# Recurrence scores as 32-key strips in TensorE's column groups

**Profiler page.** The page is one execution under the profiler, slowest core; times in us unless marked ns, Lnnn a source line. Parts: engine busy times, 40 slices in busy tenths (PEclk is TensorE's granted clock), DMA queues, the critical chain, the costliest instruction groups (busy, mean ns, idle before and its releaser), DMA issues.

```text
span 1815.7 us, 28871 instructions
## 1 busy us (share of the span) xinstructions
PE 1749.9 (96%) x12252; PEld 1664.8 (92%) x12252; DVE 1028.5 (57%) x1233; ACT 785.5 (43%) x938; POOL 263.9 (15%) x151
## 2 busy tenths in 40 slices
PE   7999999999999989999999999899999999999998
PEld 6999988999986889999989999899898869899997
DVE  5454355768688554444354443658595874645433
ACT  5353344323366445442354432443323763544423
POOL 0112000032225001110011110000404240012100
PEclk9999999999999999999999999999999999999998
DMA  4444433544444434454435444344535363344432
GB/s 148 150 152 141 160 119 116 151 132 120 138 147 151 143 100 156 139 162 139 158 99 159 141 156 145 97 139 128 157 117 155 122 186 117 96 159 139 161 140 75
DMA packets 237468, 250.12 MB, mean 138 GB/s; under 512 B 6921, under 2 KB 221649, under 8 KB 237383
## 3 DMA queue, kind: packets, MB, share of 16 engines
q1 hardware_dynamic: 199264, 230.18, 39.8%
q10 hardware_dynamic: 38118, 18.72, 3.7%
HBM read 228.36 MB, written 20.52 MB: 137 GB/s over the span
## 4 chain that ended last, share of the span: by engine, by line
PE 90%; DVE 5%; ACT 2%; issue 2%; DMA 1%; ACTq 0%; SPq 0%; DVEq 0%
PE PS L1571 26%; PE PS L1573 25%; PE PS L1572 25%; PE PS L1674 3%; PE PS L1591 2%; PE PS L1806 1%; DMA ssm_sample<-SIN 1%; DVE ACC L1296 1%; DVE ST L1465 1%; PE PS L1795 1%; PE PS L1681 0%; PE PS L1927 0%; DVE MS L1207 0%; PE PS L1636 0%; ACT WH L676 0%
## 5 line engine op out<-in xcount | busy, mean ns | idle before, releaser
L1076 DVE TENSOR_TENSOR WL<-RAW,WH 128x2048 fp32r<-128x2048 f32 x200 | 467.0, 2335 | 432.0 <-ACT WH L676 431.7
L1571 PE MATMUL PS<-XH,WH 128*128 128x320 f32 x2144 | 681.9, 318 | 1.9 <-DVE GO L1374 1.8
L1573 PE MATMUL PS<-XH,WL 128*128 128x320 f32 x2144 | 665.5, 310 | 0.0
L1572 PE MATMUL PS<-XL,WH 128*128 128x320 f32 x2144 | 665.2, 310 | 0.0
L676 ACT ACTIVATE WH<-RAW 128x2048 fp32r<-128x2048 f32 x200 | 382.6, 1913 | 553.3 <-PE PS L1573 553.0
L1571 PEld LDWEIGHTS PS<-XH,WH 128*128 128x128 f32 x2144 | 405.3, 189 | 23.3 <-issue 16.7
L1572 PEld LDWEIGHTS PS<-XL,WH 128*128 128x128 f32 x2144 | 405.3, 189 | 3.5 <-issue 1.4
L1573 PEld LDWEIGHTS PS<-XH,WL 128*128 128x128 f32 x2144 | 405.0, 189 | 0.0
L1571 PE MATMUL PS<-HH,WH 128*128 (+1 forms) x1056 | 334.2, 317 | 5.0 <-ACT SQS L1026 3.6
L1572 PE MATMUL PS<-HL,WH 128*128 (+1 forms) x1056 | 329.0, 312 | 0.0
L1573 PE MATMUL PS<-HH,WL 128*128 (+1 forms) x1056 | 328.9, 311 | 0.0
(11 more groups left out here) (289 smaller groups left out, 1552.7 us busy)
## 6 DMA issues: line engine op xcount, KB each, us to landing
RAW<-w_in SPq DMA_DIRECT2D x52, 1024.0 KB, 5.3
RAW<-ffn_w_gate SPq DMA_DIRECT2D x44, 1024.0 KB, 5.3
RAW<-ffn_w_up SPq DMA_DIRECT2D x44, 1024.0 KB, 5.3
RAW<-ffn_w_down SPq DMA_DIRECT2D x44, 1024.0 KB, 4.9
RAW<-w_out SPq DMA_DIRECT2D x16, 1024.0 KB, 5.0
SIN<-state_ssm SPq DMA_DIRECT2D x16, 512.0 KB, 4.2
ssm_sample<-SIN SPq DMA_DIRECT2D x16, 512.0 KB, 4.8
SIN<-state_hgrn ACTq DMA_DIRECT2D x12, 512.0 KB, 4.4
```

Of the source, the lines that this page charges most:

```text
L1076: V.tensor_tensor(WL[:, slot, :], RAW[:, slot, :], WH[:, slot, :].bitcast(F32), ALU.subtract).then_inc(lo_ready.sem, 1)
L1571: pe.matmul(out, wh, hi, start=first, stop=False)
L1572: pe.matmul(out, wh, lo, start=False, stop=False)
L1573: return pe.matmul(out, wl, hi, start=False, stop=last_)
```

**Old kernel.**

- time, median of 3 runs: 1815.07 us (1814.64 to 1816.83)
- span of the profiled execution: 1815.7 us
- TensorE matmul busy: 1749.9 us (96%), 12,252 instructions
- TensorE weight load busy: 1664.8 us (92%)
- VectorE busy: 1028.5 us (57%)
- ScalarE busy: 785.5 us (43%)
- chain that ended last: TensorE 90%, VectorE 5%, ScalarE 2%, issue 2%, DMA 1%
- of it the score products (line 1674): 3%

**Reference program.**

```python
def step(S, inp):                       # one chunk of the recurrence
    qc, kc, vc, gc = inp
    b = jnp.cumsum(gc, axis=2)
    o_inter = jnp.einsum('bhtk,bhkv->bhtv', qc * jnp.exp(b), S)
    diff = b[:, :, :, None, :] - b[:, :, None, :, :]
    decay = jnp.where(tril, jnp.exp(jnp.where(tril, diff, 0.0)), 0.0)
    A = jnp.einsum('bhtk,bhsk,bhtsk->bhts', qc, kc, decay)
    o_intra = jnp.einsum('bhts,bhsv->bhtv', A, vc)
    b_last = b[:, :, -1:, :]
    S_new = jnp.exp(b_last[:, :, 0, :])[..., None] * S + jnp.einsum('bhsk,bhsv->bhkv', kc * jnp.exp(b_last - b), vc)
    return S_new, o_inter + o_intra
```

**Change tried.** Each 128x128 (or 64x64) product of a level becomes one product per strip of 32 keys, written to the 32 PSUM partitions of that strip, with only a part of the queries. At levels 0 to 5 that is four strips (two for the sample tile) with 32 queries each, at level 6 two strips with 32 queries, at level 7 two strips with 64. Waits, signals, banks and picks are as before.

```diff
+STRIPS = (*(tuple((j, 32 * j, 32) for j in range(4)) for _ in range(6)), ((0, 32, 32), (2, 96, 32)), ((0, 64, 64), (1, 64, 64)))
...
         def scores(l, g, i):
+
             b = 3 * (i % 2)
             lhs, rhs = (PROJ[g][1][:], PROJ[g][2][:]) if i == 0 else (W[:, i % 2], W[:, i % 2])
             for n, (t0, tn) in enumerate(TILES if i < 4 else TILES[:2]):
                 for h in range(HG):
-                    q = pe.matmul(PS[0:tn, b + n, h * tn:(h + 1) * tn], lhs[:, h, t0:t0 + tn], rhs[:, h, t0:t0 + tn],
-                                  start=True, stop=True)
+                    for j, c0, cn in STRIPS[i][:tn // 32]:
+                        q = pe.matmul(PS[32 * j:32 * j + 32, b + n, h * tn + c0:h * tn + c0 + cn],
+                                      lhs[:, h, t0 + 32 * j:t0 + 32 * j + 32], rhs[:, h, t0 + c0:t0 + c0 + cn], start=True, stop=True)
             q.then_inc(score_ready.sem, 1)
```

**Forecast.** The prediction took gapless TensorE to bound the recurrence, with VectorE limiting the gain: scores fall from 66.7 to 50 us, 16.6 us less, of which VectorE passes 11 us, giving 1804 us, 8 times in 10 between 1793 and 1824 us.

**Effect.** The kernel now needs 0.85% less time.

| | before | after |
|---|---|---|
| time, median of 4 runs each | 1814.86 us (1813.45 to 1816.83) | 1799.95 us (1798.65 to 1801.58) |
| ratio, 95% interval | | 0.9915 (0.9903 to 0.9927) |
| span of the profiled execution | 1815.7 us | 1798.9 us |
| TensorE matmul busy, instructions | 1749.9 us, 12,252 | 1713.7 us, 13,660 |
| VectorE busy | 1028.5 us | 1028.6 us |

A forecast was written before the change was run, and what follows sets the result against it.

The forecast's parts named there:

- TensorE has no gap in these stages before, so time taken from it counts at first: Recurrence stretches: TensorE's chain runs without gap through score products and projections; the products hold 66.7 us in 640 instructions.
- One short instruction costs 24.5 ns, as in an existing burst of strips with 128 moving columns, so the scores fall by 16.6 us: Score products: 2,048 short instructions at 24.5 ns take 50 us, 16.6 us less than 66.7 us; break-even 32.6 ns.
- the price of the nearest row: Existing burst over four column groups, 32 weight and 128 moving columns: 16 instructions in 0.64 us, starting 24.5 ns apart.
- Three quarters or more of the query columns: Score products: the share of query columns the change was said to drop, while instructions rise from 640 to 2,048.
- VectorE lets through 3.5 us in each first head group and 2 us in each second, 11 us in all: Recurrence stretches: VectorE's short waits, with a little lag to give away, pass only 11 us of the 16.6 us saved.
- a wait of 3.3 us for weights: First head group's stretch: VectorE waits 3.3 us for weights, besides 2.8 us for scores.
- Long bursts run at the rate of issue, 36 ns or more, and the kernel gets slower: Strongest opposing case: at 36 ns per instruction scores take 73 us and the kernel 1821 us; slower overall given 0.25.
- Later work passes the gain on: After the recurrence stretches: later work is bound by TensorE and should pass on the gain, 11 us in all.

**Why the prediction was right, and which of its terms were not.**

The forecast was 1804 us (1793 to 1824), faster with a chance of 0.62; measured were 1799.95 us, 14.9 us faster than 1814.86 us (ratio 0.9915, 0.9903 to 0.9927).

The main cause: a short product streams only the queries its level can pick, 32 columns (64 at the last level) in place of 128, and that takes 36.6 us of work from TensorE in the four recurrence stages (one per layer and head group, from the first score product to the first product of keys and values). With the 32-key strips kept but all queries streamed again, the kernel took 1815.38 us, as before (ratio 1.0005, 0.9995 to 1.0015). Only 13.4 us of the 36.6 us shorten these stages, since VectorE then sets their pace. (36.6 us is the fall of TensorE's busy time from 204.67 us to the 168.04 us of the run with VectorE's masked copies cut, where the same strips ran at a clock of 1.00. In the changed kernel itself the fall is 32.6 us. With neighbouring strips in the same column group it is 204.67 - 189.23 = 15.4 us, so the other 21.2 us need neighbours in different groups.)

- **TensorE has no gap in these stages before, so time taken from it counts at first.** Right. It was idle for 1.4 us of 206 us, and with 6 us per stage cut from VectorE's masked copies out of PSUM (the picks) the kernel before didn't move (1814.33 us, ratio 0.9993, 0.9984 to 1.0003).
- **One short instruction costs 24.5 ns, as in an existing burst of strips with 128 moving columns, so the scores fall by 16.6 us.** This term was mis-sized by more than two. That price belongs to the 128 columns: measured again with 128 columns it was 26.8 ns, and with 32 columns it is 10 ns in the four-strip levels. The scores as a whole cost 66.7 - 36.6 = 30.1 us and not 50, or 14.7 ns for each of 2,048 instructions; the levels with only two strips pay more (0.70 us for 32 instructions with 32 columns, 1.09 us with 64). The step that failed was to take the price of the nearest row as it stood, when its streaming time was the very thing that the change cuts. It didn't show in the time, by luck: 16.6 us and 36.6 us both lie above what VectorE lets through, and the forecast of 1804 us is made of that limit alone. ("Three quarters or more of the query columns" is also too much for the sample tile, 32 in place of 64, and for the last level, 64 in place of 128.)
- **VectorE lets through 3.5 us in each first head group and 2 us in each second, 11 us in all.** Right in kind and nearly in size: the stages shortened by 4.3, 1.2, 5.2 and 2.7 us, 13.4 us in all. VectorE's waits for scores, 2.8 us in the first stage and 0.9 us in the second, are gone, and its last weighting of keys and queries (W) ends 2.8, 0.95, 3.7 and 0.9 us sooner after the start of the four stages. The prediction also named a wait of 3.3 us for weights; it stayed at 3.3 us. The rest came at the end: what TensorE does after that weighting took 6.4 to 6.7 us before and takes 4.95 us in three stages, and in the fourth (1.2 us) a halved clock took 1.5 us back. With the picks cut the gap between the two kernels grew to 22.6 us. And when the same strips were ordered so that neighbours fell into one column group, TensorE had 17.2 us more to do in the stages and the kernel took 1800.51 us, the same time; the faster order saves 1.0 us in each of the two first-group stages, and the halved clock hides most of it in the sum.
- **Long bursts run at the rate of issue, 36 ns or more, and the kernel gets slower.** Didn't happen. Bursts of 80 held 10 ns on average. A stall in the middle of a burst appeared twice, 1.6 us each.
- **Later work passes the gain on.** Right: at the end of the last stage the changed kernel was 1374.95 - 1361.38 = 13.6 us ahead, and at the end of the span 16.8 us.

A list of waits doesn't say what each is worth. TensorE waited 9.7 us for ScalarE's copies and 7.8 us for VectorE's weighted keys and queries. With 6.4 us of the waits for ScalarE taken away, by moving the last turn of the values on TensorE, the kernel took 1802.61 us, no less than without, and the waits for VectorE grew to 14.5 us. From the first score product to the end of VectorE's last weighting it was 41.57, 44.02, 41.61 and 44.04 us, against 41.58, 44.05, 41.62 and 44.06 us without the move. VectorE is the engine without a gap from the first split of weights to the end of the tree, so a wait earlier in TensorE's queue is only an early share of the same delay. The page "TensorEngine Tiling (Array Packing)" of the Trainium skill, section "PSUM Bottleneck", warns that after a fourfold speedup of TensorE the copy out of PSUM may become the bottleneck. Here the engine that makes these copies did: VectorE is busy for 172.7 us in 192.6 us of stages, 50 us of it with the masked copies, and cutting more than half of that made the changed kernel 8.2 us faster (1791.75 us). TensorE's speedup was 66.7 / 30.1 = 2.2 in the score products.

What stays open: whether ScalarE's copies set the end once VectorE is relieved (1788.17 us with the last turn moved against 1791.75 us, with overlapping intervals), and what the two stalls of 1.6 us wait for. A 16 KB packet of the instruction queue (q8) landed as each began (439.43 to 440.54 us and 1323.59 to 1324.75 us), and the burst went on 1.5 and 1.3 us after its end. In the order with neighbours in one column group, where the burst of the second layer reaches that instruction later, the gap is 0.35 us and again ends 1.3 us after such a packet. This points at the loading of instructions, of which the change has 1,408 more matmuls, but no run tested it. The stalls cost these stages nothing: the last weighting ends 44.05 and 44.06 us after their start with them, and 44.02 and 43.99 us in that other order.

**What to carry to other kernels.**

Streaming fewer moving columns is what makes a strip cheap; strips with all columns took as long as the whole products. Price a smaller instruction from a row with the same number of moving columns, or say that the price is an upper bound. Before cutting work on the busy engine, look at how long its partner waits for it: VectorE's waits for scores, 2.8 us and 0.9 us in the first two stages, told nearly how much sooner it could end. The sum of its work alone, 172.7 us under 204.7 us of TensorE, would have left room for 32 us, more than twice what came.

**What the runs showed of the hardware that was not expected.**

The matmul instructions of short fp32 products (two for each product of 128x32 by 32 columns) started 10 ns apart on average across four column groups and 20.6 ns apart in one group, with their weight loads. The page "TensorE: Matmul & The Clock Gate" of the Trainium skill, section "Wait — 56ns, not 53.3ns?", says that start-to-start never drops below about 25 ns however few the columns are. These traces don't agree with that, in either order.

A wait can cost twice. After TensorE had waited 1.95 us for VectorE's W at 470.3 us of the changed kernel, its granted clock fell to half (1.2 of 2.4 GHz), and after one of the two stalls of 1.6 us, at 1324.4 us, it fell as well. The end of the wait, then both stretches, in which TensorE has hardly a gap (window and length, TensorE's busy time, ..., granted clock):

```profile
472.25 1.58 PE L1686 MATMUL PS<-IDENT,W 128*128 128x128 f32 x12 [1.95 <-DVE W L1346]
```

```profile
core 0: us, PE busy (x) PEld busy (x) DVE busy (x) ACT busy (x) POOL busy (x), PEclk, DMA share, GB/s
...
474.00:476.00 2.00, 2.00 (x9) 2.00 (x8) 0.00 (x0) 0.73 (x2) 0.00 (x0) 0.50 0.22 49
...
1326.00:1329.00 3.00, 2.94 (x53) 2.90 (x54) 3.00 (x6) 0.58 (x1) 0.00 (x0) 0.66 0.03 5
```

The other such gaps (the other stall, at 440.4 us, and the waits for W of 1.7 us in the two first head groups) left the clock at 1.00, so the length of the gap alone doesn't tell these apart. What a fall costs depends on who sets the pace: the one after 470.3 us lies behind VectorE's last W and made the end of its stage 1.5 us longer (6.48 us against 4.95 us), the one at 1324.4 us lies amid the tree and cost its stage nothing, since VectorE's last W ended as early as without it (44.06 us after the start, 43.99 us without). In the run with the picks cut no such fall came in these stages, and TensorE's busy time for the same work was 172.07 - 168.04 = 4.0 us less.
